# The first V weights of a hybrid decoder trunk loaded, cast and multiplied in two halves of 256 columns, behind ten warm-up products in place of twelve

## The chip, the cores and the metric

The kernel runs on the 8 cores of one Trainium2 chip. Every core computes 128 of the 1024 tokens of the output and gets all the weights, so there is no traffic between the cores. The metric is the device time in microseconds (us) of the slowest core. Before the change it is 271.28 us, the median of 3 runs (270.26, 271.28 and 271.44).

A core has five engines that run beside each other and meet only at semaphores: TensorE (PE in the rows; its weight loads are PEld), VectorE (DVE), ScalarE (ACT), GpSimd (POOL) and SyncE (SP), which issues most DMAs. Rows that end in q (ACTq, SPq) are the instructions that issue DMAs.

## The reference, cut to what matters

One layer: a normed token mixer (attention heads and gated convolutions side by side), a gated MLP with a short convolution, and a last norm. The change touches only the first steps of the V projection:

```python
def rmsnorm(x, g):
    xf = x.astype(jnp.float32)
    y = xf * lax.rsqrt(jnp.mean(xf * xf, axis=-1, keepdims=True) + EPS)
    return (y * g.astype(jnp.float32)).astype(x.dtype)

h = rmsnorm(x, norm1_g[layer])
proj = h @ w_in                      # q, k, v, gate_b, gate_c, u
q, k, v, gate_b, gate_c, u = jnp.split(proj, [...], axis=-1)
...
x = x + hybrid_mixer(...)
x = x + conv_glu_ffn(rmsnorm(x, norm2_g[layer]), ...)
return rmsnorm(x, final_norm_g)
```

`x` is (1024, 1024), the V weights are (1024, 512), all in float32.

## The kernel before, in words

The kernel is one hand-written program for each engine; the order of the instructions in a program is the order on that engine, and each engine's queue is worked off strictly in that order. Waits are semaphore counts written out in the code.

**The V stage.** V is computed first, for all 1024 tokens that a core can see, in 8 steps over the model dimension (`k` = 0 to 7, `KT` = 8). In each step the 128 rows `k` of x, turned so that the model dimension lies on the partitions, are multiplied by the norm's gain `g1` (the division by the root mean square follows later, on V). To keep float32 precision at the speed of the rounded type float32r, both factors are split into a high part and a low part, and three products are summed: high by high, high by low, low by high. ScalarE makes the high part of h (`h_hi`, line 547) and from `k` = 1 on that of the weights (`wv_hi`, line 544); VectorE makes the low parts (`wv_lo` line 700, `h_lo` line 704) by subtracting the rounded value from the exact one. Each product has a 128 x 128 piece of h as weights of the array and 512 columns of V weights as moving data, and fills one PSUM bank of 512 columns. There are 8 banks, one for each group of 128 tokens, so `k` = 0 takes 24 products of 512 columns.

**The start.** The first inputs come as small pieces. `head` (132 KB, issued by SyncE) holds the first 256 tokens of `x` row block 0 and the gains; the other 768 tokens follow as `x_raw` (384 KB, SyncE's second issue). The first V weights, `wv[0]` (256 KB), are issued by ScalarE's queue on line 535, ahead of its load of the activation table. For `k` = 0 VectorE, not ScalarE, makes the high part of the weights (line 696), then the low part (line 700), then the low part of h for the first 256 tokens (line 704).

**TensorE's first products.** TensorE begins with `WARM_UP` = 12 products of a constant tile with itself (line 918), whose result is not used; they need only the first constant that GpSimd writes. Then come six products for the first two groups of tokens (line 928): two of high by high, two of high by low, two of low by high, each pair behind a wait on what it needs. The other six groups of `k` = 0 follow on lines 936, 937 and 940, behind a wait for the second piece of `h_hi`. From there on the products of the V stage, of the attention, of the output projection and of the MLP follow one another in the order of `steps`.

**Names.** `wv_hi_first` is the semaphore for the first cast weights, `wv_made` counts low parts of the weights, `h_hi_made` and `h_made` count high and low parts of h, `wv_in[0..2]` count landed V weight loads by ring slot (three slots). The lines of before that the change and the prediction touch are 535, 541, 695 to 701, 917 and 918, and 922 to 929.

Of the kernel before, what the change touches and what calls it, by code (L numbers as in the profile page):

```python
# [21 lines left out]
F32 = mybir.dt.float32  # L22
F32R = mybir.dt.float32r
ALU = mybir.AluOpType
ACT = mybir.ActivationFunctionType

P = 128
# [15 lines left out]
X_RING, WV_RING, WK_RING, PROB_RING, A_RING, WD_RING = 3, 3, 2, 4, 4, 4  # L43
# [10 lines left out]
DVE_OUT = 640  # L54
SPLIT_LAG = 1
FIRST = 256
WARM_UP = 12


def key_order(S):  # L60
# [72 lines left out]
def build_program(nc, head_d, xt, xo, wv, wk, wa, wb, wd, params_d, gf, bias_d, halo_bias_d, out):  # L133
# [4 lines left out]
    DA = wv.shape[2]  # L138
# [25 lines left out]
    with ctx:  # L164
        def sb(name, shape, dt=F32, scope=ctx):
            return scope.enter_context(nc.sbuf_tensor(name, shape, dt))

        def sem(name):
            return ctx.enter_context(nc.semaphore(name))
# [29 lines left out]
        with ExitStack() as mixer:  # L199

            with ExitStack() as values:
# [4 lines left out]
                wv_raw = sb("wv_raw", [P, WV_RING, DA], F32, values)  # L206
                wv_hi = sb("wv_hi", [P, WV_RING, DA], F32R, values)
                wv_lo = sb("wv_lo", [P, WV_RING, DA], F32R, values)
# [22 lines left out]
            with ExitStack() as split:  # L231
                h_hi = sb("h_hi", [P, KT, S], F32R, split)
                h_lo = sb("h_lo", [P, KT, S], F32R, split)
# [44 lines left out]
        banks = [t[:, n * HALF:(n + 1) * HALF] for t in scores for n in range(2)] + [t[:, :] for t in rest]  # L278
# [6 lines left out]
        wv_in = [sem(f"wv_in{n}") for n in range(WV_RING)]  # L285
# [6 lines left out]
        wv_hi_made, wv_made = sem("wv_hi_made"), sem("wv_made")  # L292
        h_hi_made, h_made = sem("h_hi_made"), sem("h_made")
        x_squared, ss_summed, ss_hi_made, ss_split = (sem(n) for n in ("x_squared", "ss_summed", "ss_hi_made", "ss_split"))
        wv_hi_first = sem("wv_hi_first")
        v_step, v_full = sem("v_step"), sem("v_full")
        v_by_act, v_by_dve, v_scaled = sem("v_by_act"), sem("v_by_dve"), sem("v_scaled")
        wk_hi_made, wk_made = sem("wk_hi_made"), sem("wk_made")
# [85 lines left out]
            eng.wait_ge(v_by_dve if bank % 2 else v_by_act, bank // 2 + 1)  # L384


        first_row, whole = [slice(0, FIRST), slice(FIRST, S)], [slice(0, S)]

        def pieces(k):
            return k + 2  # L390
# [3 lines left out]
        def x_load(k, part):  # L394

            if k == 0:
                return (head_in, x_rest_in)[first_row.index(part)], 16
            return x_in[k % X_RING], 16 * (k // X_RING + (k % X_RING > 0))

        def x_piece(k, part):  # L400

            return head[:, 0:FIRST] if k == 0 and part == first_row[0] else x_raw[:, k % X_RING, part]
# [109 lines left out]
        def _(act):  # L512
# [19 lines left out]
                    act.wait_ge(down_done, i - WD_RING + 1)  # L532
                act.activation(wd_hi[:, i % WD_RING], wd_raw[:, i % WD_RING], ACT.Copy).then_inc(wd_hi_made, 1)  # L533

            act.dma_start(wv_raw[:, 0, :], wv[0]).then_inc(wv_in[0], 16)
            act.preload_act_table_set("natural_log_exp_and_others")

            for k in range(KT):
                n = k % WV_RING
                if k >= 1:  # L540
                    act.wait_ge(wv_in[n], 16 * (k // WV_RING + 1))
                    if k >= WV_RING:
                        act.wait_ge(v_step, k - WV_RING + 1)
                    act.activation(wv_hi[:, n, :], wv_raw[:, n, :], ACT.Copy).then_inc(wv_hi_made, 1)
                for part in (first_row if k == 0 else whole):
                    act.wait_ge(*x_load(k, part))
                    act.activation(h_hi[:, k, part], x_piece(k, part), ACT.Copy, scale=g1[:, k:k + 1]).then_inc(h_hi_made, 1)
                if k >= 3:
                    act.wait_ge(ss_summed, k - 2)
                for part in (first_row if k == 0 else whole):  # L550
                    act.activation(x_sq[:, 0 if k == 0 else 1 + k % 2, part], x_piece(k, part), ACT.Square).then_inc(x_squared, 1)
# [21 lines left out]
            for s in steps:  # L573
# [43 lines left out]
                elif s[0] == "as":  # L617
                    j = s[1]
                    n = AS_ORDER.index(j)
# [50 lines left out]
        def _(dve):  # L670
            chain = 0

            def link(ins):

                nonlocal chain
                chain += 1
                ins.then_inc(dve_chain, 1)
                return chain
# [13 lines left out]
            for k in range(KT):  # L692
                n = k % WV_RING
                if k == 0:
                    dve.wait_ge(wv_in[0], 16)
                    dve.tensor_copy(wv_hi[:, 0, :], wv_raw[:, 0, :]).then_inc(wv_hi_first, 1)
                    dve.wait_ge(wv_hi_first, 1)
                else:
                    dve.wait_ge(wv_hi_made, k)
                dve.tensor_tensor(wv_lo[:, n, :], wv_raw[:, n, :], wv_hi[:, n, :].bitcast(F32),  # L700
                                  ALU.subtract).then_inc(wv_made, 1)
                for m, part in enumerate(first_row if k == 0 else whole):
                    dve.wait_ge(h_hi_made, m + 1 if k == 0 else pieces(k))
                    dve.scalar_tensor_tensor(out=h_lo[:, k, part], in0=x_piece(k, part), scalar=g1[:, k:k + 1],
                                             in1=h_hi[:, k, part].bitcast(F32), op0=ALU.mult, op1=ALU.subtract).then_inc(h_made, 1)
                if k >= 1:
                    dve.wait_ge(x_squared, pieces(k))
                    if k >= 2:
                        dve.wait_ge(ss_summed, k - 1)
                    dve.tensor_tensor(x_sq[:, 0, :], x_sq[:, 0, :], x_sq[:, 1 + k % 2, :], ALU.add).then_inc(ss_summed, 1)  # L710
# [52 lines left out]
            for s in steps:  # L763
# [36 lines left out]
                elif s[0] == "p":  # L800
# [14 lines left out]
                    else:  # L815
                        yj = y[:, j % 2, :]
                        dve.wait_ge(y_started, j + 1)
                        for tap in (1, 0):
                            n = link(dve.scalar_tensor_tensor(out=yj, in0=cu[:, tap:tap + OWN], scalar=mix_w[:, tap, j:j + 1],
                                                              in1=yj, op0=ALU.mult, op1=ALU.add))  # L820
# [42 lines left out]
                elif s[0] == "as":  # L863
                    j = s[1]
                    n = AS_ORDER.index(j)
# [41 lines left out]
        def _(pe):  # L907
# [8 lines left out]
            pe.wait_ge(consts, 1)  # L916
            for _ in range(WARM_UP):
                pe.matmul(banks[7][:, 0:P], mean_all[:, :], mean_all[:, :], start=True, stop=True)  # L918
# [1 line left out]


            early = range(FIRST // P)
            for (made, h_part), (w_made, w_part) in (((h_hi_made, h_hi), (wv_hi_first, wv_hi)), ((h_hi_made, h_hi), (wv_made, wv_lo)),
                                                     ((h_made, h_lo), (wv_made, wv_hi))):
                pe.wait_ge(made, 1)
                pe.wait_ge(w_made, 1)
                for t in early:
                    pe.matmul(banks[t], h_part[:, 0, t * P:(t + 1) * P], w_part[:, 0, :], start=h_part is h_hi and w_part is wv_hi,  # L928
                              stop=False)
            for k in range(KT - 1):  # L930
                n = k % WV_RING
                tokens = range(len(early) if k == 0 else 0, NT)
# [9 lines left out]
            n = (KT - 1) % WV_RING  # L942
# [52 lines left out]
            for s in steps:  # L995
# [8 lines left out]
                elif s[0] == "K":  # L1004
                    _, j, hf = s
                    n = j % WK_RING
# [29 lines left out]
                elif s[0] == "halo":  # L1036
                    pe.wait_ge(turn_drained, tp_number["tp", 3] + 1)
                    for j in range(NJ):
                        ins = pe.matmul(pv_bank[group_rows(j), :], q_halo[:, j, :], keys[:, j, HALO_KEY:HALO_KEY + HALF],
                                        start=True, stop=True)  # L1040
# [15 lines left out]
                elif s[0] == "pv":  # L1056
# [7 lines left out]
                    for t in order:  # L1064
                        held, seen = turned(t)
                        for h in (2 * j, 2 * j + 1):
                            ins = pe.matmul(values(j)[own(h), seen], V[:, t, h * HD:(h + 1) * HD], probT[:, h, held],  # L1067
                                            start=t == order[0], stop=t == order[-1])
# [22 lines left out]
                elif s[0] == "down":  # L1091
                    i = s[1]
                    n = i % WD_RING
# [9 lines left out]
                elif s[0] == "side":  # L1103
                    _, i, hf = s
                    n = i % WD_RING
# [100 lines left out]
```

## Time and profile before

| what | value |
|---|---|
| time, median of 3 runs | 271.28 us |
| profiled execution, its own time | 271.28 us |
| its span on the slowest core (core 4) | 268.7 us |
| spans of the 8 cores | 268.1 to 268.7 us |
| TensorE busy | 262.3 us (98%) |
| VectorE busy | 160.3 us (60%) |
| ScalarE busy | 97.2 us (36%) |
| mean granted TensorE clock of the cores | 0.995 to 0.998 |

The profile is of one execution. The span goes from the first instruction to the last on a core; the device time has 2.58 us more around it (271.28 - 268.7). In the list of instructions in order of time, the first column is the start in us from the start of the span, the second the length in us, then engine, line, operation, output <- inputs, the shape and the count of merged instructions; in square brackets stands how long the engine sat idle before it, and for whom. A product of float32 operands stands as two MATMUL rows (the 12 warm-up products as x24). The lengths of matmul rows overlap, so the pace of TensorE is read from one start to the next.

### The profile page before, as it was taken

What the parts mean: (1) busy time and instruction counts of PE and PEld (TensorE: products, weight loads), DVE (VectorE), ACT (ScalarE), POOL (GpSimd) and SP (SyncE); (2) the same over time, 40 slices, a digit from 0 to 9 for tenths busy, and PEclk for the clock granted to TensorE, in tenths of its full rate; (3) what the DMA queues carried; (4) which work ended last, traced back from release to release, by engine and by line L of the source; (5) the groups of instructions that cost most, each with busy time, mean ns of one, the idle gap of its engine ahead of it and who ended that gap; (6) DMA issues with size and microseconds to landing.
All of it is one profiled execution on the core that took longest, in us unless ns stands there. A gap on an engine that the chain in (4) does not pass through costs nothing.

```text
span 268.7 us, 4918 instructions; the slowest of 8 cores (268.1 to 268.7 us)
## 1 busy us (share of the span) xinstructions
PE 262.3 (98%) x1958; PEld 238.6 (89%) x1958; DVE 160.3 (60%) x391; ACT 97.2 (36%) x196; POOL 5.7 (2%) x20
## 2 busy tenths in 40 slices
PE   8999999999999999999999999999999999999991
PEld 8888888889887988799999999999999999999981
DVE  2796571395317531852150579997877777777772
ACT  2984360611013400463151634334224223233262
POOL 2000000050000000000000000000000000000000
PEclk9999999999999999999999999999999999999998
DMA  7998998383040131999998899999999999442002
GB/s 197 252 322 261 302 323 312 121 260 131 2 156 0 39 121 23 257 326 329 337 332 279 217 319 320 295 301 326 345 338 337 323 309 328 165 141 96 0 1 78
DMA packets 17014, 59.92 MB, mean 223 GB/s; under 512 B 1888, under 2 KB 2272, under 8 KB 16864
## 3 DMA queue, kind: packets, MB, share of 16 engines
q1 hardware_dynamic: 16704, 59.16, 69.3%
q10 hardware_dynamic: 288, 0.46, 0.5%
q8 instruction: 15, 0.25, 0.4%
q14 instruction: 7, 0.06, 0.1%
HBM read 59.08 MB, written 0.52 MB: 222 GB/s over the span
## 4 chain that ended last, share of the span: by engine, by line
PE 98%; ACT 0%; issue 0%; DVE 0%; POOL 0%; ACTq 0%; POOLq 0%
PE score L975 24%; PE bank L975 21%; PE bank L911 10%; PE bank L913 9%; PE bank L912 9%; PE bank L937 2%; PE bank L936 2%; PE bank L940 2%; PE score L936 2%; PE score L937 2%; PE score L940 2%; PE bank L918 2%; PE bank L1067 2%; PE bank L1054 2%; PE score L1033 1%; PE score L928 1%
## 5 line engine op out<-in xcount | busy, mean ns | idle before, releaser
L975 PEld LDWEIGHTS score<-h_norm,b_early 128*128 128x128 f32 x320 | 37.1, 191 | 0.6
L975 PE MATMUL score<-h_norm,b_early 128*128 128x130 f32 x320 | 37.3, 275 | 0.0
L689 DVE TENSOR_TENSOR wd_lo<-wd_raw,wd_hi 128x1024 fp32r<-128x1024 f32 x21 | 25.6, 1219 | 0.0
L911 PE MATMUL bank<-h_hi,wk_hi 128*128 128x512 f32 x64 | 25.2, 394 | 0.0
L912 PE MATMUL bank<-h_lo,wk_hi 128*128 128x512 f32 x64 | 24.9, 390 | 0.0
L913 PE MATMUL bank<-h_hi,wk_lo 128*128 128x512 f32 x64 | 24.9, 389 | 0.0
L566 ACT ACTIVATE act_z<-z_g 128x128 f32<-128x128 f32 x22 | 6.8, 310 | 48.8 <-DVE z_g L736 48.8
L533 ACT ACTIVATE wd_hi<-wd_raw 128x1024 fp32r<-128x1024 f32 x22 | 22.9, 1043 | 0.0
L797 DVE TENSOR_TENSOR keys<-bank,rstd 128x512 f32<-128x512 f32 x8 | 5.5, 692 | 22.7 <-PE bank L913 22.7
L975 PEld LDWEIGHTS bank<-h_norm,b_early 128*128 128x128 f32 x160 | 18.6, 191 | 0.3
L975 PE MATMUL bank<-h_norm,b_early 128*128 128x130 f32 x160 | 18.7, 275 | 0.0
L911 PE MATMUL bank<-wd_hi,a_hi 128*128 128x512 f32 x44 | 18.7, 424 | 0.0
L913 PE MATMUL bank<-wd_hi,a_lo 128*128 128x512 f32 x44 | 17.1, 389 | 0.0
L912 PE MATMUL bank<-wd_lo,a_hi 128*128 128x512 f32 x44 | 17.1, 389 | 0.0
L975 PEld LDWEIGHTS bank<-h_own,b_early 128*128 128x128 f32 x128 | 15.0, 190 | 0.9 <-issue 0.8
L975 PE MATMUL bank<-h_own,b_early 128*128 128x132 f32 (+1 forms) x128 | 15.6, 276 | 0.0
L975 PE MATMUL bank<-h_own,a_ring 128*128 128x130 f32 (+1 forms) x128 | 15.4, 276 | 0.0
L975 PEld LDWEIGHTS score<-h_norm,b_late 128*128 128x128 f32 x128 | 14.9, 191 | 0.2
L975 PE MATMUL score<-h_norm,b_late 128*128 128x130 f32 x128 | 15.1, 275 | 0.0
L975 PEld LDWEIGHTS bank<-h_own,a_ring 128*128 128x128 f32 x128 | 14.9, 191 | 0.1
L911 PEld LDWEIGHTS bank<-h_hi,wk_hi 128*128 128x128 f32 x64 | 12.0, 188 | 2.7 <-issue 0.3
L913 PEld LDWEIGHTS bank<-h_hi,wk_lo 128*128 128x128 f32 x64 | 12.0, 188 | 2.5
(185 smaller groups left out, 462.1 us busy)
## 6 DMA issues: line engine op xcount, KB each, us to landing
b_early<-in_wb SPq DMA_DIRECT2D x37, 512.0 KB, 13.7
wd_raw<-in_wd SPq DMA_DIRECT2D x22, 512.0 KB, 11.0
b_late<-in_wb SPq DMA_DIRECT2D x15, 512.0 KB, 14.4
a_ring<-in_wa SPq DMA_DIRECT2D x8, 512.0 KB, 6.8
b_early<-in_wa SPq DMA_DIRECT2D x8, 512.0 KB, 14.7
x_raw<-in_xt SPq DMA_DIRECT2D x7, 512.0 KB, 5.8
wk_raw<-in_wk SPq DMA_DIRECT2D x4, 512.0 KB, 5.3
bias<-in_bias SPq DMA_DIRECT2D x1, 2048.0 KB, 9.0
```

Of the source, the lines that this page charges most:

```text
L533: act.activation(wd_hi[:, i % WD_RING], wd_raw[:, i % WD_RING], ACT.Copy).then_inc(wd_hi_made, 1)
L566: act.activation(act_z[:, i % 2, :], z["g"][:, i % 2, :], ACT.Silu).then_inc(silu_done, 1)
L689: dve.tensor_tensor(wd_lo[:, n], wd_raw[:, n], wd_hi[:, n].bitcast(F32), ALU.subtract).then_inc(wd_made, 1)
L797: dve.tensor_tensor(half(keys[:, j, :], hf), p, half(rstd, hf), ALU.mult).then_inc(ring_drained, 1)
L911: pe.matmul(p, l_hi, r_hi, start=first, stop=False)
L912: pe.matmul(p, l_hi, r_lo, start=False, stop=False)
L913: return pe.matmul(p, l_lo, r_hi, start=False, stop=last)
L918: pe.matmul(banks[7][:, 0:P], mean_all[:, :], mean_all[:, :], start=True, stop=True)
L936: pe.matmul(banks[t], h_hi[:, k, t * P:(t + 1) * P], wv_hi[:, n, :], start=k == 0, stop=False)
L937: pe.matmul(banks[t], h_hi[:, k, t * P:(t + 1) * P], wv_lo[:, n, :], start=False, stop=False)
L940: ins = pe.matmul(banks[t], h_lo[:, k, t * P:(t + 1) * P], wv_hi[:, n, :], start=False, stop=False)
L975: ins = pe.matmul(p, tile[:, k, :], rhs(k), start=first and k == ks[0], stop=last and k == ks[-1])
```

## The change

The load of the first V weights, `wv[0]`, is issued as two DMAs of 256 columns each, with a semaphore for each. VectorE casts the halves one by one, each behind its own half's landing, then makes the low part of each half. TensorE's six first products become ten: high by high for the first half of the columns (two groups of tokens), then for the second half, then high by low in the same way, and last the two of low by high, still over all 512 columns. The warm-up products are ten. The waits on `wv_in[0]` for later loads of that slot count one load less, since the first load has semaphores of its own.

```diff
-WARM_UP = 12
+WARM_UP = 10
...
-        wv_hi_first = sem("wv_hi_first")
+        wv_first_in, wv_first = [sem(f"wv_first_in{n}") for n in range(2)], sem("wv_first")
...
+        first_cols = [slice(0, DA // 2), slice(DA // 2, DA)]
...
-            act.dma_start(wv_raw[:, 0, :], wv[0]).then_inc(wv_in[0], 16)
+            for n, part in enumerate(first_cols):
+                act.dma_start(wv_raw[:, 0, part], wv[0][:, part]).then_inc(wv_first_in[n], 16)
...
-                    act.wait_ge(wv_in[n], 16 * (k // WV_RING + 1))
+                    act.wait_ge(wv_in[n], 16 * (k // WV_RING + (n > 0)))
...
-                    dve.wait_ge(wv_in[0], 16)
-                    dve.tensor_copy(wv_hi[:, 0, :], wv_raw[:, 0, :]).then_inc(wv_hi_first, 1)
-                    dve.wait_ge(wv_hi_first, 1)
+                    for m, cols in enumerate(first_cols):
+                        dve.wait_ge(wv_first_in[m], 16)
+                        dve.tensor_copy(wv_hi[:, 0, cols], wv_raw[:, 0, cols]).then_inc(wv_first, 1)
+                    for m, cols in enumerate(first_cols):
+                        dve.wait_ge(wv_first, m + 1)
+                        dve.tensor_tensor(wv_lo[:, 0, cols], wv_raw[:, 0, cols], wv_hi[:, 0, cols].bitcast(F32),
+                                          ALU.subtract).then_inc(wv_made if m else wv_first, 1)
...
-            for (made, h_part), (w_made, w_part) in (((h_hi_made, h_hi), (wv_hi_first, wv_hi)), ((h_hi_made, h_hi), (wv_made, wv_lo)),
-                                                     ((h_made, h_lo), (wv_made, wv_hi))):
-                pe.wait_ge(made, 1)
-                pe.wait_ge(w_made, 1)
+            pe.wait_ge(h_hi_made, 1)
+            for m, cols in enumerate(first_cols):
+                pe.wait_ge(wv_first, m + 1)
                 for t in early:
-                    pe.matmul(banks[t], h_part[:, 0, t * P:(t + 1) * P], w_part[:, 0, :], start=h_part is h_hi and w_part is wv_hi,
-                              stop=False)
+                    pe.matmul(banks[t][:, cols], h_hi[:, 0, t * P:(t + 1) * P], wv_hi[:, 0, cols], start=m == 0, stop=False)
+            for m, cols in enumerate(first_cols):
+                if m == 0:
+                    pe.wait_ge(wv_first, 3)
+                else:
+                    pe.wait_ge(wv_made, 1)
+                for t in early:
+                    pe.matmul(banks[t][:, cols], h_hi[:, 0, t * P:(t + 1) * P], wv_lo[:, 0, cols], start=False, stop=False)
+            pe.wait_ge(h_made, 1)
+            for t in early:
+                pe.matmul(banks[t], h_lo[:, 0, t * P:(t + 1) * P], wv_hi[:, 0, :], start=False, stop=False)
```

On TensorE, at the start of its program, before the change (`mean_all` is the constant tile, `score` and `bank` are PSUM banks, a count stands for products of one kind in a row):

```order
L918 MATMUL bank<-mean_all 128x128 x12
L928 MATMUL score<-wv_hi,h_hi 128x512 x2
L928 MATMUL score<-wv_lo,h_hi 128x512 x2
L928 MATMUL score<-wv_hi,h_lo 128x512 x2
L936 MATMUL score<-wv_hi,h_hi 128x512
```

The same place with the change:

```order
L924 MATMUL bank<-mean_all 128x128 x10
L933 MATMUL score<-wv_hi,h_hi 128x256 x4
L940 MATMUL score<-wv_lo,h_hi 128x256 x4
L943 MATMUL score<-wv_hi,h_lo 128x512 x2
L950 MATMUL score<-wv_hi,h_hi 128x512
```

Two warm-up products are gone, four products of 512 columns stand as eight of 256, and what follows from line 936 (now 950) on is the same.

On VectorE, at the start of its program, before the change:

```order
L696 CAST wv_hi<-wv_raw 128x512
L700 TENSOR_TENSOR wv_lo<-wv_raw,wv_hi 128x512
L704 SCALAR_TENSOR_TENSOR h_lo<-head,h_hi 128x256
L704 SCALAR_TENSOR_TENSOR h_lo<-x_raw,head,h_hi 128x768
L700 TENSOR_TENSOR wv_lo<-wv_raw,wv_hi 128x512
```

The same place with the change:

```order
L699 CAST wv_hi<-wv_raw 128x256 x2
L702 TENSOR_TENSOR wv_lo<-wv_raw,wv_hi 128x256 x2
L710 SCALAR_TENSOR_TENSOR h_lo<-head,h_hi 128x256
L710 SCALAR_TENSOR_TENSOR h_lo<-x_raw,head,h_hi 128x768
L706 TENSOR_TENSOR wv_lo<-wv_raw,wv_hi 128x512
```

Cast and low part stand as two each; the order behind them is the same. On ScalarE's queue the one issue of line 535 stands as two ahead of the table load, and SyncE's and GpSimd's programs are the same.

## Rows read from the trace of the kernel before

**Rows 1.** The page's busy times of the slowest core's engines: us, share, instructions.

```profile
PE 262.3 (98%) x1958; PEld 238.6 (89%) x1958; DVE 160.3 (60%) x391; ACT 97.2 (36%) x196; POOL 5.7 (2%) x20
```

**Rows 2.** Waits of TensorE on core 4: us in total, times, longest.

```profile
PE bank L918 <- POOL mean_all L497: 1.0, 1, 1.0
```

**Rows 3.** TensorE on core 4 in order of time, from single short stretches.

```profile
0.99 5.49 PE L918 MATMUL bank<-mean_all 128*128 128x128 f32 x24 [0.99 <-POOL mean_all L497]
6.13 0.77 PE L928 MATMUL score<-wv_hi,h_hi 128*128 128x512 f32 x1
6.70 0.60 PE L928 MATMUL score<-wv_hi,h_hi 128*128 128x512 f32 x1
7.13 0.41 PE L928 MATMUL score<-wv_lo,h_hi 128*128 128x512 f32 x1
7.62 0.39 PE L928 MATMUL score<-wv_hi,h_lo 128*128 128x512 f32 x1
8.08 0.40 PE L936 MATMUL score<-wv_hi,h_hi 128*128 128x512 f32 x1
```

**Rows 4.** Weight loads of line 928, core 4: ns min/median/max, start, first and last.

```profile
L928 PEld LDWEIGHTS score<-wv_hi,h_hi x2: 333/333/333, 6.1 to 6.3; 128*128 128x128 f32 x2
...
L928 PEld LDWEIGHTS score<-wv_hi,h_lo x2: 187/190/192, 7.4 to 7.6; 128*128 128x128 f32 x2
```

**Rows 5.** First product of line 936 on core 7, then on core 3.

```profile
7.56 0.39 PE L936 MATMUL score<-wv_hi,h_hi 128*128 128x512 f32 x1
...
7.87 0.39 PE L936 MATMUL score<-wv_hi,h_hi 128*128 128x512 f32 x1
```

**Rows 6.** TensorE's last product, on core 4, then core 3, then core 7.

```profile
262.87 0.39 PE L913 MATMUL bank<-wd_hi,a_lo 128*128 128x512 f32 x1
...
262.66 0.39 PE L913 MATMUL bank<-wd_hi,a_lo 128*128 128x512 f32 x1
...
262.34 0.39 PE L913 MATMUL bank<-wd_hi,a_lo 128*128 128x512 f32 x1
```

**Rows 7.** ScalarE, then VectorE, on core 4 at the start, in order of time.

```profile
3.61 0.51 ACT L547 ACTIVATE h_hi<-head 128x256 fp32r<-128x256 f32 x1 [1.16 <-DMA head<-in_head]
6.53 0.94 ACT L547 ACTIVATE h_hi<-x_raw,head 128x768 fp32r<-128x768 f32 x1 [2.41 <-DMA x_raw<-in_xt]
...
3.88 0.43 DVE L696 CAST wv_hi<-wv_raw 128x512 fp32r<-128x512 f32 x1 [3.88 <-DMA wv_raw<-in_wv]
...
4.95 0.48 DVE L704 SCALAR_TENSOR_TENSOR h_lo<-head,h_hi 128x256 fp32r<-128x256 f32 x1
```

**Rows 8.** TensorE on core 3 at the start, in order of time.

```profile
0.99 4.43 PE L918 MATMUL bank<-mean_all 128*128 128x128 f32 x24 [0.99 <-POOL mean_all L497]
6.13 0.70 PE L928 MATMUL score<-wv_hi,h_hi 128*128 128x512 f32 x2 [0.71 <-DVE wv_hi L696]
6.86 0.70 PE L928 MATMUL score<-wv_lo,h_hi 128*128 128x512 f32 x2
7.40 0.63 PE L928 MATMUL score<-wv_hi,h_lo 128*128 128x512 f32 x2
```

**Rows 9.** ScalarE, then VectorE, on core 3 at the start, in order of time.

```profile
5.22 0.51 ACT L547 ACTIVATE h_hi<-head 128x256 fp32r<-128x256 f32 x1 [2.77 <-DMA head<-in_head]
6.68 0.94 ACT L547 ACTIVATE h_hi<-x_raw,head 128x768 fp32r<-128x768 f32 x1 [0.95 <-DMA x_raw<-in_xt]
...
5.56 0.43 DVE L696 CAST wv_hi<-wv_raw 128x512 fp32r<-128x512 f32 x1 [5.56 <-DMA wv_raw<-in_wv]
6.02 0.69 DVE L700 TENSOR_TENSOR wv_lo<-wv_raw,wv_hi 128x512 fp32r<-128x512 f32 x1
6.63 0.48 DVE L704 SCALAR_TENSOR_TENSOR h_lo<-head,h_hi 128x256 fp32r<-128x256 f32 x1
```

**Rows 10.** A VectorE operation of two inputs on 1024 columns, core 4.

```profile
11.33 1.22 DVE L710 TENSOR_TENSOR x_sq<-x_sq 128x1024 f32<-128x1024 f32 x1
```

**Rows 11.** The issue of the first V weights on ScalarE's queue, core 4.

```profile
0.74 0.40 ACTq L535 DMA_DIRECT2D wv_raw<-in_wv  x1
```

More of the change, by code:

```diff
@@ L694, in _ @@
                 if k == 0:
-                    dve.wait_ge(wv_in[0], 16)
-                    dve.tensor_copy(wv_hi[:, 0, :], wv_raw[:, 0, :]).then_inc(wv_hi_first, 1)
-                    dve.wait_ge(wv_hi_first, 1)
+                    for m, cols in enumerate(first_cols):
[5 more added lines that the diff above has]
+                                          ALU.subtract).then_inc(wv_made if m else wv_first, 1)
                 else:
                     dve.wait_ge(wv_hi_made, k)
-                dve.tensor_tensor(wv_lo[:, n, :], wv_raw[:, n, :], wv_hi[:, n, :].bitcast(F32),
-                                  ALU.subtract).then_inc(wv_made, 1)
+                    dve.tensor_tensor(wv_lo[:, n, :], wv_raw[:, n, :], wv_hi[:, n, :].bitcast(F32),
+                                      ALU.subtract).then_inc(wv_made, 1)
                 for m, part in enumerate(first_row if k == 0 else whole):
```

## The prediction

> **What bounds the kernel now.** I read the busy times first: TensorE is busy for 262.3 of 268.7 us, so only its own time counts [rows 1]. The waits of TensorE come next: on the slowest core it waits once, 0.99 us for the first constant, and never again [rows 2]. Then the question is where in TensorE's stream time can be saved. From the first product of line 936 on, the stream is the same length on every core: 262.87 - 8.08 = 254.79 us on core 4, 262.66 - 7.87 = 254.79 on core 3, 262.34 - 7.56 = 254.78 on core 7 [rows 3, 5, 6]. So the cores differ by when line 936 starts and by little else, a start that is 0.5 us earlier ends 0.5 us earlier, and nothing behind it takes the gain back. Core 7 has the earliest start of the eight, and core 4, the slowest core, the latest. The whole case is therefore: when does line 936 start on the latest core.
>
> Core 4 shows what sets it [rows 3, 4]. The warm-up rows pace at (6.13 - 0.99) / 24 = 0.214 us. Behind them the products of 512 columns start 0.57 and 0.43 us apart, and from 7.13 on two of them take 0.49 and then 0.46 us, 0.23 each. Their weight loads go from 333 ns to 190 ns at the same place. That is TensorE's clock rising from its 1.2 GHz level to 2.4 GHz at about 7.13 us; the engine had worked without a gap since 0.99 (the mean granted clock of 0.996 over the span does not show it). Everything ahead of that point runs at half speed, useful or not. On this core the operands are there early: the first `h_hi` ends at 3.61 + 0.51 = 4.12, the cast weights at 3.88 + 0.43 = 4.31, the first `h_lo` at 4.95 + 0.48 = 5.43 [rows 7]. TensorE reaches them at 6.13, so 1.7 us of warm-up run while the work lies ready.
>
> Core 3 is the other kind [rows 8, 9]. Its 24 warm-up rows take 4.43 us, not 5.49, so its clock rose inside them: 1.06 us saved at about 0.1 us a row is 10 rows at the high level, which puts the rise near 4.2 us (an estimate). There the weights land only at 5.56, and TensorE waits 0.71 us for the cast. So across cores the rise lies between 4.2 and 7.1 us, and the landing of the same load between 3.88 and 5.56.
>
> **The change part by part.** *Two warm-up products fewer.* That is four rows of 0.214 us, 0.86 us, so the warm-ups of a core at the low level end at 5.27, not 6.13. TensorE is still at 1.2 GHz there, and if the clock rises at 7.13 as before, the 0.86 us are filled with useful products at half speed. On core 4: 7.13 - 5.27 = 1.86 us, less the 0.14 us by which the first product is longer than the second (0.57 against 0.43), makes 1.72 us, or 4.0 products of 512 columns. The remaining 2 of the 6 cost 0.23 each, 0.46, and line 936 could start at 7.59: 0.49 us earlier than 8.08. In short, two products that cost 0.46 us late at full speed are done early in time that warm-ups had.
>
> *What is late next.* Line 936 needs the second piece of `h_hi`, which no edit touches. It ends at 6.53 + 0.94 = 7.47 on core 4 and at 6.68 + 0.94 = 7.62 on core 3 [rows 7, 9]. From the end of an operation to TensorE's start behind it core 3 shows 6.13 - 5.99 = 0.14 us and 6.86 - 6.71 = 0.15 us [rows 8, 9]. So line 936 cannot start before 7.62 on core 4 and 7.77 on core 3. The first costs almost nothing (7.59 against 7.62); the second makes core 3 the slowest core, with a gain of 8.08 - 7.77 = 0.31 us.
>
> *The load in two.* Its issue takes 0.40 us from 0.74 [rows 11]; the second half is issued some 0.43 us later, and ScalarE's table load behind it moves by as much, which is hidden (ScalarE then idles 1.16 us before its first operation). The second half may land as the whole did (the landing comes 3.14 us behind the issue on core 4, so most of it is not the issue's) or up to 0.43 us later. I take no delay to 0.2 us for it, and the first half somewhat earlier; both ends stay in the range.
>
> *VectorE's halves.* An operation with two inputs takes 0.69 us on 512 columns and 1.22 on 1024 [rows 9, 10], so a half of 256 takes 0.69 - 0.26 = 0.43. The cast of a half lies between half of 0.43 and all of it; I take 0.29, the same fixed part of some 0.16 us plus half of the rest. An operation starts about 0.08 us before the one ahead of it ends (6.02 + 0.69 against 6.63). Behind the landing of the second half on core 3, at 5.56: cast to 5.85, low part of the first half from 5.80, of the second from 6.15, `h_lo` from 6.50 to 6.98, against 6.63 to 7.11 before. So if the second half lands when the whole did, the chain is 0.13 us shorter, and a delay over 0.13 us makes it longer. TensorE would then start low by high at 6.98 + 0.15 = 7.13 and be through at 7.59, inside the 7.77 set by `h_hi`. A delay of up to 0.18 us is free there. On core 4 the chain ends near 5.4 and TensorE needs it at about 7.0: hidden by 1.5 us.
>
> The Trainium skill ("VectorE: DVE Perf Modes", the section on the TRN2 errata) says that operations on SBUF pay a fixed extra for each instruction and asks for tiles of 512 elements or more, which speaks against halves of 256. The trace agrees on the fixed part, about 0.16 us from 0.69 and 1.22. By that rule two more instructions lengthen the chain by 0.3 us; by the order of the rows a part of it runs before the second half is there. Either way the low-by-high products on core 3 end ahead of 7.77, and the sum stays.
>
> *Eight products of 256 columns for four of 512.* The columns are the same; four more weight loads are not. At the low level a warm-up row starts every 0.214 us though its weight load lasts 333 ns, so loads lie beside products; a half at 1.2 GHz should take the same 0.214. That is the nearest row and I take zero extra. The upper end is a load that isn't hidden, 0.333 a half: by 7.13 us 5.2 of 8 halves would be done, the other 2.8 at 0.19 cost 0.53, the last two products 0.46, and line 936 starts at 8.12, no gain. The lower end is zero; fewer columns cannot take less than their share.
>
> *The sum.* Latest start 7.77 in place of 8.08: the span 268.7 - 0.31 = 268.4, plus the 2.58 us around it, 270.97. The profiled execution is itself the median of the runs, 271.28, so the forecast stands against both: 271.0 us, 0.1% faster. Within 0.5% is what a measurement of this kernel cannot tell from no change, that is 269.9 to 272.6.
>
> **The rivals.**
>
> *No wait takes over.* If the 768 tokens land on every core as early as on core 4 or earlier, the latest start is 7.6 to 7.62 and the time 270.8. For it: the landing moves by itself, and the 768 tokens come 0.15 us apart on cores 3 and 4 [rows 7, 9]. Against it: of eight cores the latest counts.
>
> *The second half lands late.* With 0.43 us of delay `h_lo` on a core like 3 ends at 7.41, TensorE starts low by high at 7.56 and line 936 at 8.02: 271.2, no change. The issue time speaks for it; against it, that the landing differs by 1.7 us between cores 3 and 4 with the same issue [rows 7, 9], so other things set it. The Trainium skill ("DMA: Bandwidth & Descriptors", on issuing engines not being separate queues) holds that such transfers share the same 16 engines and that issuing more of them saves only issue time, which is on this rival's side; no row here shows a load in halves.
>
> *The clock rises later: slower.* The gap of core 3 came after the rise and did not take the clock down: behind it the products keep 0.23 to 0.27 us [rows 8]. A gap ahead of the rise is in no row. With warm-ups ending at 5.27 at the low level, a core whose operands come as late as core 3's (5.87) would idle 0.6 us before the rise. If that puts the rise off, say by the spread seen between cores, 7.1 - 4.2 = 2.9 us, half of it is lost: 2.9 x (1 - 0.23 / 0.43) = 1.35 us. From 7.59 that makes 8.94, 0.86 us later than 8.08: 272.1, slower by 0.3%; with the idle time of such a core itself 272.4. It decides as soon as one core in eight has both a late landing and a late rise. In this execution core 3, which waited, rose early.
>
> *The split eats the gain* is the unhidden weight load above: 8.12, 271.3.
>
> **How the numbers follow.** Forecast (a wait for `h_hi` takes over, 271.0): 0.48. No wait takes over (270.8): 0.17. Second half late or split not hidden (271.2 to 271.3): 0.22. Clock later (272.1 to 272.4): 0.13. All of these lie within 0.5%. What carries a result outside is the spread of runs: three runs of one kernel lie 1.18 us apart, which is as much as rise and landing of the latest core can move. From the forecast it would take 1.05 us to be faster than 269.9, a chance of 0.06; from the clock's case 0.3 to 0.5 us to be slower than 272.6, which I put at a third of 0.13, 0.05 with rounding. Same: 0.89. The range of 270.1 to 272.0 takes in the first three cases with 0.7 us of spread on either side and the lower edge of the last.
>
> **What would show it.** In the changed profile: the x24 warm-up rows stand as x20 and end 0.86 us earlier on cores at the low level; the halves start 0.21 us apart before the rise and about 0.11 after; line 950 (936 before) starts at 7.6 to 7.8 on the latest core, behind an idle time released by ScalarE's `h_hi`; the last product comes 254.8 us later. Wrong would be: a start of 8.0 or later with weight loads of 333 ns beyond 7.5 us (the clock), a wait for `wv_lo` or `h_lo` there (the landing), or a stream from line 950 on that is not 254.8 us long.

## The result: 0.87% slower, and the profile after

The changed kernel takes 273.55 us (median of 5 runs, 272.72 to 274.52), against 271.37 us for the kernel before (median of 5 runs). The ratio is 1.0087, with a 95% interval from 1.0070 to 1.0105. The forecast was 271.0 us, the range 270.1 to 272.0.

Busy times and the chain that ended last, from the page of the changed kernel on its slowest core, core 1; they answer to [rows 1]:

```profile
PE 263.6 (97%) x1958; PEld 239.3 (88%) x1958; DVE 160.4 (59%) x393; ACT 97.2 (36%) x196; POOL 5.7 (2%) x20
...
PE 95%; DMA 3%; DVE 0%; ACT 0%; issue 0%; ACTq 0%
```

On the page of the kernel before, the chain reads:

```profile
PE 98%; ACT 0%; issue 0%; DVE 0%; POOL 0%; ACTq 0%; POOLq 0%
```

TensorE is still what bounds the span, but 3% of the chain is now a DMA. The waits of TensorE on the same core (us in total, times, longest), which answer to [rows 2]:

```profile
PE score L933 <- DVE wv_hi L699: 2.4, 1, 2.4
PE bank L924 <- POOL mean_all L498: 1.0, 1, 1.0
```

One wait is new: TensorE waits 2.4 us for the cast weights. The instructions on core 1 in order of time show where; first TensorE, which answers to [rows 3]:

```profile
0.99 4.63 PE L924 MATMUL bank<-mean_all 128*128 128x128 f32 x20 [0.99 <-POOL mean_all L498]
5.28 0.77 PE L933 MATMUL score<-wv_hi,h_hi 128*128 128x256 f32 x2
8.41 0.50 PE L933 MATMUL score<-wv_hi,h_hi 128*128 128x256 f32 x2 [2.35 <-DVE wv_hi L699]
8.74 0.83 PE L940 MATMUL score<-wv_lo,h_hi 128*128 128x256 f32 x4
9.47 1.22 PE L943 MATMUL score<-wv_hi,h_lo 128*128 128x512 f32 x2
10.49 0.63 PE L950 MATMUL score<-wv_hi,h_hi 128*128 128x512 f32 x1
10.92 0.63 PE L951 MATMUL score<-wv_lo,h_hi 128*128 128x512 f32 x1
...
266.52 0.39 PE L919 MATMUL bank<-wd_hi,a_lo 128*128 128x512 f32 x1
```

Then SyncE's second issue, ScalarE and VectorE on core 1, which answer to [rows 7, 11]:

```profile
1.16 0.42 SPq L414 DMA_DIRECT2D x_raw<-in_xt  x1
...
0.74 0.88 ACTq L537 DMA_DIRECT2D wv_raw<-in_wv  x2
...
3.61 0.51 ACT L549 ACTIVATE h_hi<-head 128x256 fp32r<-128x256 f32 x1 [0.67 <-DMA head<-in_head]
7.87 0.94 ACT L549 ACTIVATE h_hi<-x_raw,head 128x768 fp32r<-128x768 f32 x1 [3.75 <-DMA x_raw<-in_xt]
...
3.92 0.29 DVE L699 CAST wv_hi<-wv_raw 128x256 fp32r<-128x256 f32 x1 [3.92 <-DMA wv_raw<-in_wv]
8.06 0.29 DVE L699 CAST wv_hi<-wv_raw 128x256 fp32r<-128x256 f32 x1 [3.85 <-DMA wv_raw<-in_wv]
```

The warm-ups end at 5.28 as worked out, and the first half is multiplied at once. Then TensorE has nothing until 8.41: the second half of the weights is cast 4.14 us behind the first. That is 0.19 us behind ScalarE's work on the 768 tokens of x (7.87), which waits for SyncE's second transfer. That is so on seven of the eight cores: the second cast starts 0.16 to 0.19 us behind the second piece of `h_hi` (0.97 on core 3), and 2.3 to 4.1 us behind the first cast.

The price on core 1 against core 4 before [rows 3, 6] is 266.52 - 262.87 = 3.65 us, in two parts. (The profiled execution is the slowest of the five runs, 274.52 us; the median lost 2.18 us, so these are the parts of this execution, not of the median.) Line 950 starts at 10.49 in place of 8.08, 2.41 us late. And the stream from there on takes 266.52 - 10.49 = 256.03 us, not 254.79: 1.24 us more, which no wait explains. Its pace does: the products of line 950 start 0.43 us apart, not 0.23. In the rows by stretch on core 1, the third number from the end is the granted clock:

```profile
8.00:9.00 1.00, 0.59 (x4) 0.56 (x4) 0.94 (x4) 1.00 (x2) 0.00 (x0) 1.00 1.04 322
10.00:11.00 1.00, 1.00 (x4) 0.74 (x3) 0.95 (x2) 1.00 (x2) 0.00 (x0) 0.50 0.91 301
```

So the clock is at 2.4 GHz for the halves behind the gap and at 1.2 GHz for line 950; from 13 us on the same view shows 1.00 again. It fell behind a gap of 2.35 us. On core 0, where the gap was 1.35 us and the clock stayed up, line 950 starts 1.97 us behind the second cast and the stream takes 254.85. On core 1 it starts 2.43 us behind it. So of the 3.65 us, 0.46 + 1.24 = 1.70 are the clock, and 1.95 the landing.

Core 2 of the same execution lost time to the clock in another way. Its gap of 1.09 us came while the products still ran at the low pace, and they go on 0.43 us apart until 10.3 us. Line 950 starts 2.66 us behind the second cast, not 1.97 as on core 0, and the stream takes 255.45 us, not 254.85: 0.69 + 0.60 = 1.29 us. Here only the pace tells it, since the granted clock of these stretches reads 1.00.

### The profile page after: what moved, and what is told of

Read it like the earlier page. It is cut to its first block, busy times and chain, and to the rows that moved or that the text cites. A ratio compares the mean times of both kernels' runs of the same rounds, so it can differ in the third digit from the quotient of the medians.

```text
span 272.0 us, 4919 instructions; the slowest of 8 cores (268.5 to 272.0 us)
## 1 busy us (share of the span) xinstructions
PE 263.6 (97%) x1958; PEld 239.3 (88%) x1958; DVE 160.4 (59%) x393; ACT 97.2 (36%) x196; POOL 5.7 (2%) x20
## 4 chain that ended last, share of the span: by engine, by line
PE 95%; DMA 3%; DVE 0%; ACT 0%; issue 0%; ACTq 0%
PE score L989 24%; PE bank L989 21%; PE bank L917 9%; PE bank L918 9%; PE bank L919 9%; DMA wv_raw<-in_wv 3%; PE bank L950 2%; PE bank L951 2%; PE bank L954 2%; PE score L951 2%; PE score L950 2%; PE score L954 2%; PE bank L1081 2%; PE bank L1068 2%; PE score L1047 1%; PE score L943 0%
```

## The experiments

Two theories stood after the result. By the first the loss is the landing: a transfer that is issued later, on whichever queue, was taken to be served behind what was issued ahead of it. By the second the loss is that ten warm-ups are too few and TensorE idles into a low clock. A third, that halves cost by themselves, had to be kept in sight. The chips of these runs granted the kernel before, too, only about 0.92 of the full clock (first four runs, 292.5 us) or 0.96 (the others, 278.6 and 278.8 us), so only the ratios to the runs of before on the same chip are compared, and the starts of the first microseconds.

**Ten warm-ups, one load.**

```diff
-WARM_UP = 12
+WARM_UP = 10
```

> The kernel before with ten warm-up products instead of twelve; the first V weights stay one load. Theory A (the loss of the change is the landing of the second half of the load): the landing of the whole load stays at 3.9 to 5.6 us, line 936 starts at 7.6 to 7.8 on the latest core, 271.0 us (270.8 to 271.2). Theory B (the loss is the clock, which rises later when TensorE idles after fewer warm-ups): 272 us or more, with weight loads of 333 ns beyond 8 us on some core.

Measured: ratio 0.9983 (0.9963 to 1.0002). The warm-ups alone are not the loss. The forecast's gain for this part, 0.1%, is not shown either, since the interval reaches 1. TensorE on core 7, then on core 1 of this run, in order of time:

```profile
0.99 4.63 PE L918 MATMUL bank<-mean_all 128*128 128x128 f32 x20 [0.99 <-POOL mean_all L497]
5.28 1.08 PE L928 MATMUL score<-wv_hi,h_hi 128*128 128x512 f32 x2
6.20 0.63 PE L928 MATMUL score<-wv_lo,h_hi 128*128 128x512 f32 x2
6.66 0.62 PE L928 MATMUL score<-wv_hi,h_lo 128*128 128x512 f32 x2
7.12 0.39 PE L936 MATMUL score<-wv_hi,h_hi 128*128 128x512 f32 x1
...
8.44 0.47 PE L936 MATMUL score<-wv_hi,h_hi 128*128 128x512 f32 x1 [0.81 <-ACT h_hi L547]
```

Core 7 does what the prediction says in kind: no gap, and useful products in the time of two warm-ups. Line 936 starts at 7.12, ahead of the sum's 7.59, because the clock rose earlier here: the products are 0.23 us apart from 6.20 on. Core 1 shows the next wait that was named, for the second piece of `h_hi`; there the 768 tokens landed late (7.36), so that the latest start was 8.44 and not 7.8.

**The split with twelve warm-ups.**

```diff
-WARM_UP = 10
+WARM_UP = 12
```

> The change with twelve warm-up products: only the split is left. Theory A (landing): the second half lands together with the 768 tokens of x as in the change, 6 to 8 us, and the time stays within 0.5 us of the change, 273.0 to 273.6. Theory B (too few warm-ups, clock): 271.3 as before.

Measured: ratio 1.0027 (1.0007 to 1.0047). The second half is cast at 5.8 to 7.3 us, as the landing theory says, but the loss is smaller than it said. Two more warm-ups take up 0.86 us of the gap: the waits on the cores are 0 to 1.5 us, and line 950 starts at 7.8 to 9.3. Whether that lessens the loss, the times do not tell: the change itself was not run on this chip, and on another it lost 0.31% (below).

**One load, cast and products in halves.**

```diff
-            for n, part in enumerate(first_cols):
-                act.dma_start(wv_raw[:, 0, part], wv[0][:, part]).then_inc(wv_first_in[n], 16)
+            act.dma_start(wv_raw[:, 0, :], wv[0]).then_inc(wv_first_in[0], 16)
...
-                        dve.wait_ge(wv_first_in[m], 16)
+                        dve.wait_ge(wv_first_in[0], 16)
```

> The change with the first V weights as one load again; cast, low part and products stay in halves, ten warm-ups. Theory A (landing): the loss of 2.2 us is gone, 270.9 to 271.2. Theory C (halves of 256 columns cost by themselves on VectorE or by unhidden weight loads): 271.5 to 273.

Measured: ratio 0.9979 (0.9953 to 1.0005), the same within the intervals as with one load and whole products. The traces say it more closely: on core 0 four halves from 5.28 to 6.28 take as long as two whole products do on core 0 of the run with whole products, and on core 3, at the high level, four halves from 5.91 to 6.38 take 0.47 us, as two products 0.23 apart would. So the halves on VectorE and TensorE cost nothing that shows; the load in two is the loss.

**Two loads of 64 partitions.**

```diff
-            act.dma_start(wv_raw[:, 0, :], wv[0]).then_inc(wv_in[0], 16)
+            for n in range(2):
+                act.dma_start(wv_raw[own(n), 0, :], wv[0][own(n), :]).then_inc(wv_first_in[n], 16)
```

> Ten warm-ups; cast and products whole as before; the first V weights as two loads again, but of 64 partitions with all 512 columns each (64 rows of 2 KB each, not 128 rows of 1 KB). Theory A1 (the DMA engines take rows from the two queues by turns, so a load of 128 rows on ScalarE's queue ends with a load of 128 rows on SyncE's): the two loads together have 128 rows and end with the head's 128, cast at 3.8 to 5.6 us, 271.0. Theory A2 (a second load issued at 1.2 us is served behind the 768 tokens because of its issue time): cast at 6 to 8 us, 273 or more. Theory A3 (it is late only by its issue, 0.43 us): cast 0.4 us later, 271.2 to 271.4.

Measured: ratio 1.0099 (1.0069 to 1.0129); the cast starts at 6.3 to 8.0 us, the time that was expected if the issue time decides. ScalarE, then VectorE, on core 2 of this run, in order of time:

```profile
0.74 1.19 ACTq L537 DMA_DIRECT2D wv_raw<-in_wv  x2
...
3.26 0.51 ACT L549 ACTIVATE h_hi<-head 128x256 fp32r<-128x256 f32 x1
5.11 0.93 ACT L549 ACTIVATE h_hi<-x_raw,head 128x768 fp32r<-128x768 f32 x1 [1.35 <-DMA x_raw<-in_xt]
...
7.96 0.43 DVE L699 CAST wv_hi<-wv_raw 128x512 fp32r<-128x512 f32 x1 [7.96 <-DMA wv_raw<-in_wv]
```

The two loads together have the 128 rows of the whole load, and yet the weights come 2.85 us behind the 768 tokens. Two issues take 1.19 us here, not 0.88, so the second is later still. The Trainium skill ("DMA: Bandwidth & Descriptors", queues, rings and completion order) says that each DMA engine takes turns between the queues that have work, packet by packet. The traces agree in so far as the packets of both queues run in the same stretches. For each queue the view of the DMAs gives packets, MB and the packets' time as a share of the 16 engines; q1 is SyncE's queue, q10 ScalarE's. First core 1 of the change, from 3.5 to 5.5 and from 5.5 to 7.6 us; then core 2 of the run with the two loads of 64 partitions, from 4.8 to 7.5; last core 4 before, from 3.6 to 6.2:

```profile
q1 hardware_dynamic: 106, 0.30, 61.3%
q10 hardware_dynamic: 86, 0.08, 24.2%
...
q1 hardware_dynamic: 204, 0.49, 92.2%
q10 hardware_dynamic: 58, 0.05, 6.6%
...
q1 hardware_dynamic: 198, 0.51, 61.7%
q10 hardware_dynamic: 55, 0.09, 11.4%
...
q1 hardware_dynamic: 275, 0.68, 100.0%
```

In the change the second half does not stand behind the tokens, it runs among them: its 128 packets of 1 KB start between 3.68 and 7.54 us on core 1, the tokens' 128 packets of 3 KB between 2.99 and 7.33, 88 of them after the second half's first. So the two end together (0.05 to 0.5 us apart on seven of the cores), though the half is a third of the bytes. Before the change no packet of ScalarE's queue is left in that stretch: on every core the tokens' packets began 0.8 to 1.2 us behind the first of the whole load's. With 64 partitions the second piece's packets begin only at 3.7 to 4.5 us, when 59 to 107 of the tokens' 128 have started. It then runs beside SyncE's next load as well, the V weights of the second step, whose packets begin at 3.8 to 4.8 us; on core 2, 46 of its 64 packets start after the last of the tokens'. That both queues keep to strict turns, packet for packet, these counts do not show.

**One whole load, issued second.**

```diff
+            act.dma_start(params[:, 0:64], params_d[:, 0:64]).then_inc(params_in, 16)
             act.dma_start(wv_raw[:, 0, :], wv[0]).then_inc(wv_in[0], 16)
...
-            sp.dma_start(params[:], params_d).then_inc(params_in, 16)
+            sp.dma_start(params[:, 64:NPAR], params_d[:, 64:NPAR]).then_inc(params_in, 16)
```

with ten warm-ups, and ScalarE's wait on `params_in` at 32.

> Ten warm-ups and the first V weights as one whole load, as in the run with one load, but ScalarE's queue first issues 32 KB of the parameters, so that the whole load is issued at about 1.2 us, beside the 768 tokens, not at 0.74. Theory A2 (a transfer is served by when it is issued, over both queues): the whole load lands with or behind the 768 tokens, cast at 6 to 8 us, 0.8 to 1.2% slower than before although nothing is split. Rival S (the split into rows of 1 KB or into two transfers is what is slow): cast at 4 to 6 us, within 0.2% of before.

Measured: ratio 1.0100 (1.0065 to 1.0136), with nothing split. That is as slow as the change in its first measurement (1.0087, another chip); on this chip the change measured 1.0031 in another session (below). The cast starts at 5.5 to 8.0 us, 0.17 to 0.41 us behind the second piece of `h_hi` on every core. ScalarE, VectorE and TensorE on core 2 of this run:

```profile
1.17 0.46 ACTq L536 DMA_DIRECT2D wv_raw<-in_wv  x1
...
7.77 0.94 ACT L548 ACTIVATE h_hi<-x_raw,head 128x768 fp32r<-128x768 f32 x1 [4.23 <-DMA x_raw<-in_xt]
...
8.03 0.43 DVE L697 CAST wv_hi<-wv_raw 128x512 fp32r<-128x512 f32 x1 [8.03 <-DMA wv_raw<-in_wv]
...
8.60 1.19 PE L929 MATMUL score<-wv_hi,h_hi 128*128 128x512 f32 x2 [2.97 <-DVE wv_hi L697]
```

An issue 0.43 us later (1.17, not 0.74 as in [rows 11]) goes with casts at 6.73 us on the mean of the cores, against 4.45 with the whole load issued first on the same chip (the last run below): 2.28 us of landing. The packets say what it shares the engines with. On core 2, from 3.5 to 4.5 us:

```profile
q1 hardware_dynamic: 36, 0.11, 64.8%
q10 hardware_dynamic: 25, 0.05, 22.9%
```

Here, too, tokens and weights run among each other; their last packets end 0.1 to 0.8 us apart. One thing beside the issue time differs: the 32 KB of parameters are ahead on the same queue. Their packets are through by about 2.8 us, the weights' begin at 3.1 to 3.5. No run has a second load on ScalarE's queue with nothing of SyncE's beside it, so what the place on the queue costs by itself is not measured.

**The second half issued ahead of the tokens.** The change, with the second half's load moved:

```diff
-            for n, part in enumerate(first_cols):
-                act.dma_start(wv_raw[:, 0, part], wv[0][:, part]).then_inc(wv_first_in[n], 16)
+            act.dma_start(wv_raw[:, 0, first_cols[0]], wv[0][:, first_cols[0]]).then_inc(wv_first_in[0], 16)
...
+            sp.dma_start(wv_raw[:, 0, first_cols[1]], wv[0][:, first_cols[1]]).then_inc(wv_first_in[1], 16)
             load_x(0)
```

> The change, with the second half's load issued by SyncE between the head and the 768 tokens. Theory A2: the second half lands 0.2 to 0.7 us behind the first, at 4.2 to 6 us, the 768 tokens some 0.4 us later than with one load; the loss is gone, 0.1% faster to 0.1% slower than before. Rival S (the split): second half at 6 us or later, 0.5% or more slower.

Measured: ratio 1.0010 (0.9980 to 1.0040). VectorE on core 3 of this run, in order of time:

```profile
4.01 0.29 DVE L699 CAST wv_hi<-wv_raw 128x256 fp32r<-128x256 f32 x1 [4.01 <-DMA wv_raw<-in_wv]
4.48 0.29 DVE L699 CAST wv_hi<-wv_raw 128x256 fp32r<-128x256 f32 x1 [0.18 <-DMA wv_raw<-in_wv]
```

The same two pieces of 1 KB rows are now cast 0.6 us apart at most (4.14 and 4.76 on core 6). What is left is the price on the other side: the tokens come later, by 0.5 us on the mean of the cores (`h_hi` at 6.70, against 6.21 with one load on this chip), and line 950 waits for `h_hi` on the latest cores, up to 8.43 us. The split shows no gain even when its order is mended.

**The gap filled.** The change, with five products of the constant tile between the halves:

```diff
+                for _ in range(5 if m == 0 else 0):
+                    pe.matmul(banks[7][:, 0:P], mean_all[:, :], mean_all[:, :], start=True, stop=True)
```

> The change with five more products of the constant tile between the high-by-high products of the first half and the wait for the second half, so that TensorE works through the wait. Theory K (a part of the loss is the clock, low because TensorE idles): the products of line 950 run at the high level on more cores, the stream behind the first of them comes back to its length before, and the time is 0.2 to 0.5% under the change, so 0.4 to 0.7% slower than before. Rival L (landing alone): no gain, 0.8 to 1.0% slower than before as the change.

Measured: ratio 1.0045 (1.0016 to 1.0073). That lies in the range that was expected if the clock is a part of the loss, but the expectation set it against the 0.87% of the first measurement; the next run is the one to compare with.

**The change once more**, on the chip of the run with the filled gap, in another session.

> The change itself once more, on the chip on which the two kernels beside it run, to set them against it directly. Theory A2 and the clock: 0.8 to 1.0% slower than before.

Measured: ratio 1.0031 (1.0002 to 1.0060), a smaller loss than in the first measurement and than the 0.8 to 1.0% expected; why is open. The two intervals, of the change and of the filled gap, overlap, and the filled gap is not the faster one, so the time shows no gain from filling it. What the clock costs one core, the traces of the two profiled executions show. In this run, on one chip and in one execution, TensorE on core 0 and then on core 3:

```profile
7.40 0.50 PE L933 MATMUL score<-wv_hi,h_hi 128*128 128x256 f32 x2 [1.73 <-DVE wv_hi L699]
...
9.48 0.63 PE L950 MATMUL score<-wv_hi,h_hi 128*128 128x512 f32 x1
9.90 0.63 PE L951 MATMUL score<-wv_lo,h_hi 128*128 128x512 f32 x1
...
272.78 0.39 PE L919 MATMUL bank<-wd_hi,a_lo 128*128 128x512 f32 x1
...
7.22 0.51 PE L933 MATMUL score<-wv_hi,h_hi 128*128 128x256 f32 x2 [1.36 <-DVE wv_hi L699]
...
8.86 0.40 PE L950 MATMUL score<-wv_hi,h_hi 128*128 128x512 f32 x1
9.09 0.39 PE L951 MATMUL score<-wv_lo,h_hi 128*128 128x512 f32 x1
...
270.98 0.39 PE L919 MATMUL bank<-wd_hi,a_lo 128*128 128x512 f32 x1
```

Core 0 waited 1.73 us and runs the products of line 950 at 0.42 us each; core 3 waited 1.36 us and runs them at 0.23. From line 950 on the stream takes 263.30 us on core 0 and 262.12 on core 3: 1.18 us for the same work on one die, and 0.44 us more lie ahead of line 950 (2.43 against 1.99 us behind the second cast). With the gap filled no core waits, and core 5, whose second cast is as late as 6.68 us, runs on at the high level (same view, that run):

```profile
5.85 1.73 PE L935 MATMUL bank<-mean_all 128*128 128x128 f32 x10
7.34 0.48 PE L933 MATMUL score<-wv_hi,h_hi 128*128 128x256 f32 x2
...
8.65 0.40 PE L952 MATMUL score<-wv_hi,h_hi 128*128 128x512 f32 x1
8.89 0.39 PE L953 MATMUL score<-wv_lo,h_hi 128*128 128x512 f32 x1
```

Its stream from there on is 270.42 - 8.65 = 261.77 us. In this execution the products run 0.23 us apart from line 952 on (950 in the change) on all eight cores; in the repeated change they run at 0.42 to 0.43 on four of the eight. So the clock part of the loss is there and goes with the gap, in one execution each; how much of the median it makes up is not measured.

**Ten warm-ups, one load, the tokens in three pieces.** The first row block of x is loaded and split as 256, 256 and 512 tokens, and TensorE waits for the last piece only before the fifth group of tokens:

```diff
-        first_row, whole = [slice(0, FIRST), slice(FIRST, S)], [slice(0, S)]
+        first_row, whole = [slice(0, FIRST), slice(FIRST, HALF), slice(HALF, S)], [slice(0, S)]
...
-                pe.wait_ge(h_hi_made, pieces(k))
+                pe.wait_ge(h_hi_made, 2 if k == 0 else pieces(k))
                 for t in tokens:
+                    if k == 0 and t == NT // 2:
+                        pe.wait_ge(h_hi_made, pieces(0))
```

> One whole load, ten warm-ups, and the 768 tokens loaded and made into high and low parts in two pieces of 256 and 512, so that TensorE goes on with two groups of tokens when the first 256 are there. If the wait for the high part of the 768 tokens is what holds the run with one load and ten warm-ups, as its rows of cores 1, 3 and 4 say, the wait shrinks by some 0.3 us on the latest core: 0.2 to 0.35% faster than before. If the extra operations and the extra issue take it back: 0.1% faster to 0.1% slower.

> One whole load, ten warm-ups, the first row block of x in three pieces, once more. If the wait for the 768 tokens is the last one at the start (latest start of line 936 at 7.6 us in its first run, 8.4 with two pieces): 0.15 to 0.35% faster than before, ahead of the run with two pieces. Otherwise within 0.1% of the run with two pieces.

> One whole load and ten warm-ups once more, to narrow the interval of the first run (0.9983, from 0.9963 to 1.0002). By the forecast's own sum without the split: 0.1% faster, 0.9985 to 0.9995. If the gain of the first run was noise: 1.000.

Measured: with three pieces 0.9989 (0.9955 to 1.0023) and 0.9975 (0.9948 to 1.0002); with two pieces, once more, 1.0004 (0.9979 to 1.0029). The latest start of line 936 is 7.6 and 7.7 us with three pieces, 8.4 and 8.1 with two. The wait is shorter or gone. Whether the kernels with ten warm-ups and one load are faster than the kernel before, none of their five intervals says, since all reach 1. The gain that they leave open is 0.5% at the most (0.9948), and 0.2% with two pieces once more (0.9979).

## Why the prediction was wrong, point by point

**What bounds the kernel: right.** The start of line 936 (now 950) on the latest core decides, and nothing behind it takes anything back. On cores whose clock stayed up the stream is again 254.85 us (core 0 after, 262.96 - 8.11); where it fell it is up to 256.24 us (core 5). The prediction had named a stream of another length as a sign of being wrong.

**Two warm-ups fewer: right in the trace.** The warm-ups end at 5.28 (forecast 5.27), and with one load line 936 starts at 7.1 to 7.6 us on the cores that then wait for nothing. That it makes the kernel faster, the times do not show (0.9983 and 1.0004, both intervals reach 1).

**What is late next: right in kind, for the kernel with one load.** It is the second piece of `h_hi`; ScalarE's latest start on it changes from run to run (7.36 us on core 1 there, 6.68 in [rows 9]), so that the latest start of line 936 was 8.44 and 8.14 us, not 7.77; the forecast gain of 0.31 us is not to be seen.

**The load in two: the step that failed.** The prediction took a delay of none to 0.2 us for the second half and 0.43 us as the most, the length of one issue. It was cast at 6.1 to 8.1 us, where the whole load before was cast at 3.8 to 5.6: 2.3 us later on the mean of the cores, and 2.3 to 4.1 us behind the first half. What was left out is what SyncE issues in that time: the 768 tokens, 384 KB, at 1.16 us, just ahead of ScalarE's second issue. The second half shares the DMA engines with them and ends with them. The prediction itself held that such transfers share the same 16 engines, and drew only the issue time from it. It saw that the landings of one load differ by 1.7 us between cores with the same issue [rows 7, 9], and took it as a sign that the issue matters little. The whole load issued second showed the same late landing with nothing split, the second half issued by SyncE ahead of the tokens took it away.

**The rival of the late half** named the place of the loss but priced the delay at 0.43 us, 271.2, too little for the same reason.

**The rival of the clock** was right that a gap can cost the clock, and wrong on where: not a gap ahead of the first products, but the one between the halves, which the landing opened. As it was told, a gap ahead of the rise that puts the rise off, it happened on core 2, where it cost 1.29 us against a forecast of 1.35. On core 1 the clock fell from the high level, which the prediction had not foreseen; the 1.70 us there came on top of 1.95 us of landing.

**The halves on VectorE and TensorE: right.** A cast of 256 columns takes 0.29 us as taken, the four more weight loads cost nothing that shows (ratio 0.9979 with halves, 0.9983 without).

## What to carry to other kernels

Before a load is split, write down the issues of all queues in order of time and see what falls between the pieces: in these runs a second piece shared the DMA engines with the transfers that the other queue had issued by then, and ended with them or later, though they were larger. Waiting for the first piece of a pair is worth something only if the second comes before the engine is through with it; otherwise the engine has traded a short wait for a gap in its stream. And a gap on TensorE can cost twice, once for itself and once for the clock behind it, as on core 1 of the change.

## What the runs showed of the hardware that was not expected

- A small transfer on one queue can end as late as a large one on the other. The second half, 128 packets of 1 KB, ran among the tokens' 128 packets of 3 KB on every core of the change and ended at most 0.5 us behind them on seven of the eight; the whole load issued at 1.17 us, 0.43 us later than before, ended with the 384 KB issued at 1.16 us on the other queue. So the queues were not served strictly by time of issue: 83 to 107 of the tokens' packets started after the first one of the second half, which was issued later.
- TensorE's clock, once at 2.4 GHz, was at 1.2 GHz again behind waits of 1.73 us (core 0 of the repeated change) and 2.35 us (core 1 of the change), and stayed up behind 1.35 and 1.36 us. The length of the wait alone does not tell: it fell behind 1.59 us (core 5 of the change) and stayed up behind 1.66 us (core 6). The fall showed 0.2 to 1.3 us after work had begun again (cores 4 and 5 of the change), so that on most of these cores the halves behind the wait still ran at the high pace.
